# Two transformer layers with product-key experts: how the second token block's rows of the value table are gathered and summed

**Profile.** One profiled execution on the slowest core, in us unless ns is written; L12 is line 12 of the kernel. 1 busy time (PEld: TensorE's weight loads), 2 busy tenths in 40 slices (PEclk: granted clock), 3 DMA queues, 4 the chain that ended last, 5 costly groups with the idle time before them and its releaser, 6 DMA issues.

```text
span 2282.1 us, 30144 instructions
## 1 busy us (share of the span) xinstructions
PE 2016.7 (88%) x11723; PEld 1560.4 (68%) x11723; DVE 1562.7 (68%) x3132; ACT 655.8 (29%) x1105; POOL 899.2 (39%) x821
## 2 busy tenths in 40 slices
PE   9999989999999999889999979999889899754553
PEld 8786879898897787688888855568778555411111
DVE  4875467767456456766888887779866234888877
ACT  4335432322245333332111114451111245300000
POOL 0510000000000000010566657767667677777775
PEclk9999999999999999999999999999999999876766
DMA  5110245444321211024899999989999999999997
GB/s 205 58 38 31 104 169 189 164 185 185 111 93 62 104 56 56 19 89 133 314 366 414 417 374 364 385 347 412 418 419 419 419 418 419 415 418 420 410 419 302
DMA packets 147054, 589.95 MB, mean 259 GB/s; under 512 B 16336, under 2 KB 16464, under 8 KB 134240
## 3 DMA queue, kind: packets, MB, share of 16 engines
q0 software_dynamic: 110592, 402.70, 44.2%
q1 hardware_dynamic: 35136, 178.80, 20.7%
q10 hardware_dynamic: 1184, 6.53, 0.8%
HBM read 584.29 MB, written 3.67 MB: 258 GB/s over the span
## 4 chain that ended last, share of the span: by engine, by line
PE 27%; DVE 15%; DMA 12%; POOL 10%; issue 5%; ACT 1%; DVEq 0%; POOLq 0%; ACTq 0%
POOL big L2785 6%; DVE cols L2030 5%; PE ps L573 4%; PE ps L575 4%; PE ps L574 4%; PE ps L1198 4%; PE ps L1128 3%; DMA big<-utab,cols 3%; PE ps L1115 2%; DMA big<-vtab,cols 2%; POOL hres L2785 2%; DMA big<-vtab,big 2%; PE ps L1179 1%; DMA hres<-utab,cols 1%; DMA hres<-vtab,cols 1%
## 5 line engine op out<-in xcount | busy, mean ns | idle before, releaser
L1115 PE MATMUL ps<-rowb,raw 128*128 128x256 f32 x2048 | 456.8, 384 | 20.6 <-DMA raw<-ucols 16.6
L1115 PEld LDWEIGHTS ps<-rowb,raw 128*128 128x128 f32 x2048 | 388.2, 192 | 85.8 <-issue 15.5
L2709 POOL TENSOR_TENSOR small<-small,cols 128x1 f32<-128x1 f32 (+3 forms) x33 | 29.0, 879 | 885.1 <-DVE small L1644 387.1
L2785 POOL DMA_INDIRECT big<-utab,cols x139 | 175.2, 1260 | 85.5 <-issue 34.7
L1179 PE MATMUL ps<-big 128*128 128x512 f32 x164 | 119.9, 873 | 86.7 <-DMA big<-vtab,cols 50.7
L2113 DVE SCALAR_TENSOR_TENSOR big<-big 128x1024 f32<-128x1024 f32 x137 | 173.2, 1291 | 33.5 <-DMA big<-vtab,cols 24.5
L2030 DVE CUSTOM_DVE_ANT_0 cols<-big 128x1024 bf16<-128x1024 f32 x139 | 167.9, 1226 | 41.2 <-DMA big<-utab,cols 33.8
L2785 POOL DMA_INDIRECT big<-vtab,big x167 | 167.0, 1000 | 68.3 <-issue 41.5
L2616 ACT ACTIVATE Aj<-ps 128x512 f32<-128x512 f32 x64 | 68.1, 1070 | 396.0 <-PE ps L1115 396.0
L573 PE MATMUL ps<-xhb,whb 128*128 128x512 f32 (+1 forms) x432 | 167.1, 387 | 5.9 <-ACT fbig L2471 3.0
L574 PE MATMUL ps<-xhb,wlb 128*128 128x512 f32 (+1 forms) x432 | 163.9, 379 | 0.0
(11 more groups left out here) (419 smaller groups left out, 4836.0 us busy)
## 6 DMA issues: line engine op xcount, KB each, us to landing
raw<-ucols SPq DMA_DIRECT2D x128, 512.0 KB, 6.7
raw<-ff SPq DMA_DIRECT2D x32, 1024.0 KB, 4.9
raw<-w SPq DMA_DIRECT2D x24, 1024.0 KB, 4.8
raw<-ada SPq DMA_DIRECT2D x24, 1024.0 KB, 4.8
raw<-wo SPq DMA_DIRECT2D x8, 1024.0 KB, 4.8
raw<-wq SPq DMA_DIRECT2D x8, 1024.0 KB, 4.8
hres<-x SPq DMA_DIRECT2D x8, 512.0 KB, 5.0
out<-hres SPq DMA_DIRECT2D x7, 512.0 KB, 7.8
```

What stands on the lines that cost most here:

```text
L1115: ins = e.matmul(PS[b][:, c:c + 256], lhsT=un[j % NU][:, k, :], rhs=h2T[k // 4][:, k % 4, :], start=(k == 0), stop=(k == 7))
L2785: e.indirect_dma_start(gs[i], None, utab if st == "U" else vtab, bass.IndirectOffsetOnAxis(ap=idx, axis=0)).then_inc(sems[f"l_g{i}"], 16)
```

**Starting point.**

- median of 3 runs: 2289.47 us (2288.75 to 2294.24)
- the profiled execution: 2283.93 us, span 2282.1 us
- TensorE (PE) busy: 2016.7 us, 88%
- VectorE (DVE) busy: 1562.7 us, 68%
- ScalarE (ACT) busy: 655.8 us, 29%
- GpSimd (POOL) busy: 899.2 us, 39%
- transfers: 589.95 MB, mean 259 GB/s
- first and last start of L2137, which ends blocks 0 and 1: 1540.3 and 1946.6 us

**Computes.**

```python
def peer(h, w_query, sub_keys, u_tab, v_tab):          # h [1,512,1024]; u_tab, v_tab [16384, 1024]
    xt = h.reshape(-1, TOKEN_BLOCK, D)                 # 4 blocks of 128 tokens
    def block(xb):
        q = (xb @ w_query).reshape(TOKEN_BLOCK, P_HEADS, 2, P_HALF)
        s = jnp.einsum('thpk,hpnk->thpn', q, sub_keys).astype(jnp.float32)
        sv, si = lax.top_k(s, P_TOPK)
...
        fv, fpos = lax.top_k(cand, P_TOPK)
        eidx = jnp.take_along_axis(cidx, fpos, axis=-1)   # 8 heads x 16 = 128 rows of the tables per token
        g = jax.nn.softmax(fv, axis=-1)
        u = u_tab[eidx]
        act = jax.nn.gelu(jnp.einsum('td,thkd->thk', xb, u).astype(jnp.float32), approximate=False)
        return jnp.einsum('thk,thkd->td', (g * act).astype(xb.dtype), v_tab[eidx])
    return lax.map(block, xt).reshape(Bb, S, D)

def second_block(...):
...
        x = x + g1 * y
        h2 = rmsnorm_2(x, norm2_g[l]) * (1.0 + sc2) + sh2
        x = x + g2 * peer(h2, peer_w_query[l], peer_sub_keys[l], peer_u[l], peer_v[l])
    return rmsnorm_2(x, final_g)
```

**Patch.** In stage `V 1`, too, a gather now brings one row for each of the 128 tokens of the block. Of its 128 gathers, the 40 in `TILES[1]` (every third, from 1 to 118) are multiplied by TensorE with a diagonal, with sums in PSUM, and the other ones are added by VectorE; `V 2` and `V 3` keep every fourth. With that the 32-column windows of block 1 go, the transpose of its ids (`("ids", 3, 4, 44, 44)`), and the transpose and the copy of its weights; the weights of blocks 2 and 3 are put in `w_[:, t % 2, :]`, those of block 3 after the last diagonal of block 1.

```diff
--- before.py
+++ after.py
@@ -57,13 +57,14 @@
     ("U", 0): [("topk", 0, 22, 20, 124), ("ids", 0, 1, 12, 12), ("ids", 1, 2, 122, 122), ("dense", 0, 64, 0, 127)],
     ("V", 0): [("topk", 22, 40, 0, 14), ("topk", 40, 50, 15, 31), ("ids", 2, 3, 17, 17), ("ext", 0, 32, 1, 15),
                ("ext", 32, 66, 18, 31)],
-    ("U", 1): [("topk", 50, 60, 0, 36), ("ids", 3, 4, 44, 44), ("dense", 64, 124, 0, 127)],
+    ("U", 1): [("topk", 50, 60, 0, 36), ("dense", 64, 124, 0, 127)],
     ("V", 1): [("dense", 124, 128, 0, 2), ("ext", 66, 120, 3, 31)],
     ("V", 2): [("ext", 120, 132, 0, 6)],
     ("V", 3): [],
 }
 
 BEHIND = 8
+TILES = {1: tuple(range(1, 119, 3)), 2: tuple(range(2, 120, 4)), 3: tuple(range(2, 120, 4))}
 
 EARLY_DOTS = {4: (0, 2), 5: (2, 3), 6: (3, 6), 7: (6, 10), 8: (10, 14), 9: (14, 18)}
 EARLY = 18
@@ -477,11 +478,11 @@
             if n is None:
                 return None
             ps, pt = STAGES[n // NB]
-            return ("dot", pt, n % NB) if ps == "U" else ("vs" if pt >= 2 and not by_tensor(n % NB) else "vm", pt, n % NB)
-
-        def by_tensor(k):
-
-            return k % 4 == 2 and k < 120
+            return ("dot", pt, n % NB) if ps == "U" else ("vs" if pt and not by_tensor(pt, n % NB) else "vm", pt, n % NB)
+
+        def by_tensor(t, k):
+
+            return k in TILES[t]
 
         def pace(st, t, i):
 
@@ -1163,30 +1164,29 @@
                 if st == "U":
                     for k in range(NB):
                         beside_gathers(st, t, k)
-                    P.wait_ge(*at["wgt", t])
-                    turn("w_t", t, w_[:, t, :], ("w_c", t))
+                    if not t:
+                        P.wait_ge(*at["wgt", t])
+                        turn("w_t", t, w_[:, t, :], ("w_c", t))
                     continue
                 for m in range(32):
-                    if t >= 2:
-                        k = 4 * m + 2
-                        if by_tensor(k):
-                            i, landed = gathered("V", t, k)
-                            if m == 0:
-                                P.wait_ge(*at["y", t - 1])
-                            P.wait_ge(*at["dg", t, k])
-                            P.wait_ge(*landed)
-                            for hf in range(2):
-                                ins = e.matmul(PS[hf][:, :], lhsT=diag[m % 2], rhs=gs[i][:, hf * 512:(hf + 1) * 512],
-                                               start=(m == 0), stop=(m == 29))
-                            ins.then_inc(*P.mark("vm", t, k))
+                    if t:
+                        for k in range(4 * m, 4 * m + 4):
+                            if by_tensor(t, k):
+                                i, landed = gathered("V", t, k)
+                                n = TILES[t].index(k)
+                                if n == 0:
+                                    P.wait_ge(*at["y", t - 1])
+                                P.wait_ge(*at["dg", t, k])
+                                P.wait_ge(*landed)
+                                for hf in range(2):
+                                    ins = e.matmul(PS[hf][:, :], lhsT=diag[n % 2], rhs=gs[i][:, hf * 512:(hf + 1) * 512],
+                                                   start=(n == 0), stop=(k == TILES[t][-1]))
+                                ins.then_inc(*P.mark("vm", t, k))
                         beside_gathers(st, t, m)
-                        if (t, m) == (2, 16):
-                            P.wait_ge(*at["w_c", 3])
-                            turn("w_t", 3, wT[:, 1, :], ("wgt", 3))
+                        if (t, m) in ((1, 28), (2, 16)):
+                            P.wait_ge(*at["w_c", t + 1])
+                            turn("w_t", t + 1, wT[:, t - 1, :], ("wgt", t + 1))
                         continue
-                    if (t, m) == (1, 28):
-                        P.wait_ge(*at["w_c", 2])
-                        turn("w_t", 2, wT[:, 0, :], ("wgt", 2))
                     P.wait_ge(*at["wn", t, m // 2])
                     if t and m == 0:
                         P.wait_ge(*at["y", t - 1])
@@ -2092,30 +2092,36 @@
                     e.tensor_tensor(actT0[:, c], actT0[:, c], actT1[:, c], ALU.add).then_inc(*V.mark("dot", 2 + i, 127))
                     V.wait_ge(*at["gelu", 2 + i])
                     V.wait_ge(*at["gw_c", 2 + i])
-                    V.wait_ge(*at["wn", i, 15])
+                    if i == 0:
+                        V.wait_ge(*at["wn", i, 15])
                     e.tensor_tensor(wT[:, i, :], actT0[:, c], gwT[:, i, :], ALU.mult).then_inc(*V.mark("w_c", 2 + i))
 
             def take_weights(t):
                 V.wait_ge(*at["w_t", t])
-                e.tensor_copy(w_[:, t - 2, :], PS[4][:, 0:128]).then_inc(*V.mark("wgt", t))
-
-            summed = {}
+                if t == 3:
+                    V.wait_ge(*at["dg", 1, TILES[1][-1]])
+                e.tensor_copy(w_[:, t % 2, :], PS[4][:, 0:128]).then_inc(*V.mark("wgt", t))
+
+            summed, started = {}, set()
 
             def add_row(t, k):
                 i, landed = gathered("V", t, k)
                 a = k % 2 if k < 126 else 0
                 V.wait_ge(*landed)
                 V.wait_ge(*at["wgt", t])
-                if k < 2:
-                    e.tensor_scalar(sums_[a], gs[i], w_[:, t - 2, k:k + 1], None, ALU.mult).then_inc(*V.mark("vs", t, k))
+                if k == 0:
+                    started.clear()
+                if a not in started:
+                    e.tensor_scalar(sums_[a], gs[i], w_[:, t % 2, k:k + 1], None, ALU.mult).then_inc(*V.mark("vs", t, k))
+                    started.add(a)
                 else:
                     V.wait_ge(*summed[a])
-                    e.scalar_tensor_tensor(out=sums_[a], in0=gs[i], scalar=w_[:, t - 2, k:k + 1], in1=sums_[a], op0=ALU.mult,
+                    e.scalar_tensor_tensor(out=sums_[a], in0=gs[i], scalar=w_[:, t % 2, k:k + 1], in1=sums_[a], op0=ALU.mult,
                                            op1=ALU.add).then_inc(*V.mark("vs", t, k))
                 summed[a] = V.last
 
             def join_banks(t):
-                V.wait_ge(*at["vm", t, 118])
+                V.wait_ge(*at["vm", t, TILES[t][-1]])
                 V.wait_ge(*summed[1])
                 for hf in range(2):
                     c = slice(hf * 512, (hf + 1) * 512)
@@ -2130,9 +2136,9 @@
                 summed[0] = V.last
 
             def finish(t):
-                V.wait_ge(*at["vm", t, 127] if t < 2 else at["vs", t, 127])
-                V.wait_ge(*V.last)
-                if t < 2:
+                V.wait_ge(*at["vs", t, 127] if t else at["vm", t, 127])
+                V.wait_ge(*V.last)
+                if t == 0:
                     for hf in range(2):
                         ins = e.tensor_tensor(jk2[:, hf * 512:(hf + 1) * 512], PS[hf][:, :], g2b[:, hf * 512:(hf + 1) * 512], ALU.mult)
                         ins.then_inc(*(V.mark("y", t) if hf else V.mark()))
@@ -2180,8 +2186,9 @@
                     V.wait_ge(*at["gelu", t])
                     V.wait_ge(*V.last)
                     e.tensor_tensor(w_[:, t, :], w_[:, t, :], gw[:, t, :], ALU.mult).then_inc(*V.mark("wgt", t))
-                    V.wait_ge(*at["w_t", t])
-                    e.tensor_copy(wT[:, t, :], PS[4][:, 0:128]).then_inc(*V.mark("w_c", t))
+                    if t == 0:
+                        V.wait_ge(*at["w_t", t])
+                        e.tensor_copy(wT[:, t, :], PS[4][:, 0:128]).then_inc(*V.mark("w_c", t))
                     continue
                 for m in range(32):
                     if t >= 2 and m == 0:
@@ -2190,13 +2197,13 @@
                         finish_out(t - 1)
                     if (t, m) in ((1, 28), (2, 16)):
                         take_weights(t + 1)
-                    if t >= 2:
+                    if t:
                         for k in range(4 * m, 4 * m + 4):
                             if k == 124:
                                 join_banks(t)
                             if k == 126:
                                 join_sums(t)
-                            if not by_tensor(k):
+                            if not by_tensor(t, k):
                                 add_row(t, k)
                     beside_gathers(st, t, m)
             finish(NT - 1)
@@ -2651,17 +2658,16 @@
                         else:
                             ext(n)
 
-            def diagonal(t, m):
-                k = 4 * m + 2
-                if by_tensor(k):
-                    A.wait_ge(*at["wgt", t])
-                    if m >= 2:
-                        A.wait_ge(*at["vm", t, k - 8])
-                    elif t == 3:
-                        A.wait_ge(*at["vm", 2, 114 + 4 * m])
-                    else:
-                        A.wait_ge(*at["gelu", 1])
-                    e.activation(diag[m % 2], ident, ACT.Copy, scale=w_[:, t - 2, k:k + 1]).then_inc(*A.mark("dg", t, k))
+            def diagonal(t, k):
+                n = TILES[t].index(k)
```

(19 more changed lines are left out.)

**After the run.** Change in run time: +0.41%.

The changed kernel takes 2301.65 us (median of 12 runs, 2296.8 to 2311.43), the kernel before 2292.66 us over the same number of runs: a ratio of 1.0041, 95% interval 1.0026 to 1.0056. It is slower by some 9 us. Its profiled execution took 2300.64 us, close to its median; that of the kernel before (2283.93 us) is shorter than any of its 12 timed runs, so the two traces stand further apart (spans 2298.8 and 2282.1 us) than the medians.

The account below looks back on a forecast made before the run. The prediction took transfers, not an engine, to bound the kernel where the change acts. VectorE's lag near 20 us, about 14 us of it free, leaves about 6 us of idle transfers: 2289.5 + 6 = 2296 us, range 2285 to 2310.

Parts of the forecast that it names:

- The transfers bound the stage: Second block's second-table stage: transfers, not an engine, set its time, at 418 GB/s, 67.1 MB in 160 us.
- relief of TensorE is worth nothing: Second block's second-table stage: taking 128 windowed products off TensorE, busy 39.5 of 40 us, shortens nothing that sets the end.
- 172 us of work on VectorE against 160 us of transfers: Second block's second-table stage: rows 113 us, selection chains 56 us and joining sums about 3 us, against 160 us of transfers.
- 88 rows at 1.283 us: Second block's second-table stage: the row additions given to VectorE take 113 us.
- 12 us behind at the end of the second block: End of the second block's stage: VectorE falls some 12 us behind the transfers.
- its lag peaks near 20 us in the third: Third block's opening: 21 rows, three chains and the block's end take VectorE 43 us against 35, so lag nears 20 us.
- costs 6 us: Third block: lag beyond what the buffers cover becomes about 6 us of idle transfers that nothing gives back.
- 14 us of spare buffers: Third block's opening: buffers cover 17 rows, 21 us, of which a landing takes 7.4 us, so about 14 us is free.
- the sum: Whole kernel: 2289.5 us plus 6 us of idle transfers from VectorE's lag gives 2296 us.
- VectorE's 14.6 of 40 us: Second block's second-table stage before the change: VectorE is busy only 14.6 of 40 us.
- Slower: Whole kernel: a longer time than before, given a chance of 0.48; the time predicted is 2296 us.
- the same 0.42: Whole kernel: an unchanged time, given a chance of 0.42; expected where VectorE only stays inside the buffers.

**Why the prediction was right, and where its mechanism fell short.**

The main cause of the slowdown is that the second block's row additions on VectorE take away GpSimd's lead in issuing gathers, that is, how far its issuing runs ahead of the transfers, where the transfers bound the kernel and GpSimd is hardly faster than they are (1.24 us from gather to gather, 1.25 us for its transfer). They do it in two ways. Adding 88 such operations to the kernel before, which held no buffer, lengthened GpSimd's gather instruction in that stage from 947 to 1004 ns (mean of its largest group) and made the kernel 0.57% slower (0.44 to 0.70%), where the change itself made it 0.41% slower (0.26 to 0.56%). And in the changed kernel VectorE frees the third block's first buffer late, so that GpSimd stands still for 6.5 us, and the transfers run at 244 GB/s instead of 419 for 20 us: 8.4 us.

Point by point:

- *The transfers bound the stage, and relief of TensorE is worth nothing.* Right, and shown as far as the relief went: with about half of the windowed products of the second block left out of the kernel before, TensorE was busy 151.5 of 160 us instead of 158.9, waited for rows, and the time was 2293.73 us against 2294.88 (ratio 0.9973 to 1.0009). The stage moved 419 GB/s with all of them, with half and after the change.
- *The change puts 172 us of work on VectorE against 160 us of transfers, 88 rows at 1.283 us among it.* The price of a row was right: 1.288 us after. VectorE was busy 140.7 of the 160 us from 1782 to 1942 us, since the selection chains begin late in the stage and VectorE waited for rows up to 1816 us; from 1819 us on it had next to no idle time.
- *VectorE is 12 us behind at the end of the second block, its lag peaks near 20 us in the third, and that costs 6 us once 14 us of spare buffers are used up.* The sizes were about right, the place was not. The second block's last row landed at 1943.2 us and VectorE began it some 13 us later; the third block's first row landed at 1944.4 us and VectorE came to it 20.8 us later (9.0 us in the kernel before). So the peak stood at the third block's opening, not 28 rows into it: a selection chain and the block's closing operations, 7.6 us from 1957.65 to 1965.2 us, lie between the two rows. GpSimd stood still for 6.5 us, for the buffer of that first row. That this is so near the 6 us forecast is partly luck: landing took 9.5 us rather than 7.4, and GpSimd took 24.9 us rather than 21 to come round the 17 buffers, as some of its own instructions there took 1.7 to 1.9 us. Nor does less work on VectorE take the hold away. With three chains moved to the third block VectorE came to that row only 3.8 us earlier, and the time was 2302.4 us (ratio 1.0031, 1.0008 to 1.0054), because VectorE must first take weights that TensorE transposes behind rows 112 and 115, and a lighter VectorE waits there.
- *Beside VectorE's lag the sum has no other cost.* Here a term was missing from it. With VectorE adding only half of each row, GpSimd waited for no buffer over 0.4 us at the block's end, and the kernel was still 0.29% slower (0.05 to 0.54%). With the same half rows but one operand in PSUM, gather instructions over 1.1 us fell from 26 of 122 to 5 of 123 in the stage, and the rate there stayed at 419 GB/s (406 with both operands in SBUF, from 1900 to 1940 us). That kernel was 0.20% slower (0.09 to 0.30%), now with GpSimd held for 4.6 us at the block's end. The two times don't differ clear of noise, so the place of the operand is shown by the instructions and not by the time. In the changed kernel itself 7 of 123 took over 1.1 us, and their mean was 996 ns against 950. The prediction had read VectorE's 14.6 of 40 us as room in time, and not asked what its operations do to GpSimd.
- *2296 us, in the range 2285 to 2310.* Measured 2301.65, or 9.0 us more than the kernel before where 6.5 were forecast; another 3.2 us of the distance to 2296 are the kernel before itself, 2292.66 us here and 2289.47 in the runs that the forecast started from. Slower was given a chance of 0.48 and the same 0.42, so the direction was forecast weakly, and by a mechanism that is only one of the two causes.

Summed over the last 370 gathers of each profiled execution, GpSimd's issue took 490.2 us after and 479.4 before: 10.8 us more, of which 8.2 are longer instructions and 3.2 longer waits, less 0.6 in gaps. Of the 8.2 some 5.6 lie in the second block's stage (123 instructions, 996 against 950 ns on average), the rest later. The waits understate what was lost: a wait of 4.3 us in the kernel before came with the queue full and cost nothing, the 6.5 us after came with idle transfers. The sum is of one execution each, and the two stand further apart than the medians.

A dip may cost twice. Before, the lead (10.3 us from issue to landing early in the third block) was there to swallow slow instructions; after, it was 6.4 us, and further stretches of 385 and 386 GB/s followed in the third and fourth block, each 3.2 us, in work that the change hadn't touched. The kernel before with 88 added operations shows the same more strongly: its rate fell to 340 GB/s from 2160 to 2200 us, and its gather instructions took 1076 ns from 2100 to 2240 us against 982, with nothing added there. Why instructions grow in blocks that are the same as before is not shown. How much of these stretches belongs to the change and how much varies from execution to execution stays open, and so does the exact share of the two causes in the 9 us: no run kept full rows with one of the two taken away.

On contention the Trainium skill, page "SBUF — State Buffer", section "Who interferes with whom", says that a VectorE instruction with two SBUF inputs contends with a GpSimd instruction that reads SBUF, and that one with at most one SBUF input outside the two-port modes does not. The runs agree: of the gathers that overlapped most with a half-row addition, 17 of 57 took over 1.1 us with both operands in SBUF and none of 60 with one in PSUM. The same section infers that descriptor generation is not held up by tensor_tensor; here, in the kernel before with 88 added operations, 5 of 12 gathers that overlapped most with a tensor_tensor of two SBUF operands took over 1.1 us, against none of 22 with one operand in PSUM and none of 11 beside a tensor_reduce. Here the measurement decides, for indirect gathers.

**What to carry to other kernels.**

Where transfers bound a stage, look at the engine that issues them before you look at the one that computes: if its time from issue to issue is that of the transfer, its lead is a stock that is spent once, and every held buffer or slow instruction behind that is idle transfer time. Before work is moved to an engine that looks idle, ask what it does to the issuer (operands in SBUF beside GpSimd's gathers) and what stands in program order between the last row of one block and the first of the next. When lightening an engine doesn't bring its work forward, look for the wait that it runs into.

**What the runs showed of the hardware.**

The transfers of the gathers level off at 419 to 420 GB/s as long as GpSimd issues in time, in every kernel here. The Trainium skill, page "DMA: Bandwidth & Descriptors", section "Where 436 GB/s comes from", gives 435.2 GB/s as the ceiling of the ports into SBUF; the trace stays 4% below it. The same section says that transfers between HBM and SBUF are bound by the HBM side at about 358 GB/s; this core's gathers from HBM ran at 419, and the measurement decides.

An indirect gather of 128 rows of 4 KB costs GpSimd 0.93 to 0.95 us beside an idle VectorE, and none of 55 in the second block's stage of the kernel before and none of 12 in the same kernel with 88 added row operations took over 1.1 us there; beside a busy VectorE they were 3 of 69 and 23 of 107, up to 2.0 us in later stages. In that stage the mean grew by 6% (947 to 1004 ns); with what followed in the later blocks, where instructions were longer too, the kernel took 12 us more in 2292.
